# Low part of a weight slab: one GpSimd subtraction, or two of half the width

**Profile.** The page is one execution under the profiler, slowest core; times in us unless marked ns, Lnnn a source line. Parts: engine busy times, 40 slices in busy tenths (PEclk is TensorE's granted clock), DMA queues, the critical chain, the costliest instruction groups (busy, mean ns, idle before and its releaser), DMA issues.

```text
span 1958.0 us, 23221 instructions
## 1 busy us (share of the span) xinstructions
PE 1879.5 (96%) x8492; PEld 1504.4 (77%) x8492; DVE 892.4 (46%) x1274; ACT 710.9 (36%) x948; POOL 845.4 (43%) x391
## 2 busy tenths in 40 slices
PE   7999999998889799999999999998999999999996
PEld 6888888786777556878888888876887888888885
DVE  6222245325877734434222222277765575555313
ACT  6434322322222343224444422244434444444221
POOL 4444444384556512433444444342332444444441
PEclk9999999998999899999999999999999999999998
DMA  4332333242222211222323233231211222223331
GB/s 166 107 99 94 95 104 95 88 145 74 78 81 70 70 43 44 97 88 96 102 91 100 92 99 90 80 101 63 87 65 65 87 97 96 96 96 94 94 91 43
DMA packets 52528, 174.53 MB, mean 89 GB/s; under 512 B 6368, under 2 KB 6752, under 8 KB 52464
## 3 DMA queue, kind: packets, MB, share of 16 engines
q1 hardware_dynamic: 52320, 173.40, 27.5%
q10 hardware_dynamic: 144, 0.26, 0.1%
HBM read 166.56 MB, written 2.10 MB: 86 GB/s over the span
## 4 chain that ended last, share of the span: by engine, by line
PE 85%; DVE 10%; ACT 2%; issue 1%; POOL 1%; DMA 0%; SPq 0%; DVEq 0%; ACTq 0%; POOLq 0%
PE acc L1415 25%; PE acc L1417 25%; PE acc L1416 25%; PE acc L1459 1%; PE acc L1598 1%; PE acc L1461 1%; PE acc L1460 1%; PE aux L1574 1%; PE aux L1555 1%; ACT w_hi L616 1%; DVE bias L1135 1%; DVE ssum L939 1%; DVE tmp L948 1%; DVE small L1134 1%; DVE y_sq L948 1%
## 5 line engine op out<-in xcount | busy, mean ns | idle before, releaser
L539 POOL TENSOR_TENSOR w_lo<-w_raw,w_hi 128x1024 fp32r<-128x1024 f32 (+1 forms) x317 | 757.2, 2391 | 1065.8 <-ACT w_hi L616 1065.7
L1415 PE MATMUL acc<-u_hi,w_lo 128*128 128x512 f32 x1592 | 633.5, 398 | 15.5 <-DVE u_lo L931 8.5
L1416 PE MATMUL acc<-u_lo,w_hi 128*128 128x512 f32 x1592 | 626.0, 393 | 0.0
L1417 PE MATMUL acc<-u_hi,w_hi 128*128 128x512 f32 x1592 | 625.4, 393 | 0.0
L616 ACT ACTIVATE w_hi<-w_raw 128x1024 fp32r<-128x1024 f32 (+1 forms) x317 | 326.3, 1033 | 570.6 <-PE acc L1417 510.5
L1415 PEld LDWEIGHTS acc<-u_hi,w_lo 128*128 128x128 f32 x1592 | 301.5, 189 | 91.0 <-issue 17.3
L1416 PEld LDWEIGHTS acc<-u_lo,w_hi 128*128 128x128 f32 x1592 | 301.6, 189 | 64.9 <-issue 2.5
L1417 PEld LDWEIGHTS acc<-u_hi,w_hi 128*128 128x128 f32 x1592 | 301.0, 189 | 65.5 <-issue 0.8
L1415 PE MATMUL acc<-hid_hi,w_lo 128*128 128x512 f32 x528 | 208.2, 394 | 0.0
L1417 PE MATMUL acc<-hid_hi,w_hi 128*128 128x512 f32 x528 | 207.1, 392 | 0.0
L1416 PE MATMUL acc<-hid_lo,w_hi 128*128 128x512 f32 x528 | 205.0, 388 | 0.0
(11 more groups left out here) (272 smaller groups left out, 2093.6 us busy)
## 6 DMA issues: line engine op xcount, KB each, us to landing
w_raw<-in_w_up SPq DMA_DIRECT2D x132, 512.0 KB, 3.4
w_raw<-in_w_mix SPq DMA_DIRECT2D x69, 512.0 KB, 3.6
w_raw<-in_w_down SPq DMA_DIRECT2D x48, 512.0 KB, 3.5
w_raw<-in_w_gla SPq DMA_DIRECT2D x32, 512.0 KB, 3.4
w_raw<-in_w_down SPq DMA_DIRECT2D x24, 384.0 KB, 3.1
w_raw<-in_w_ple SPq DMA_DIRECT2D x10, 512.0 KB, 3.4
tmp<-tmp SPq DMA_DIRECT2D x36, 64.0 KB, 2.0
h<-in_xT SPq DMA_DIRECT2D x8, 256.0 KB, 5.4
```

What stands on the lines that cost most here:

```text
L539: pool.tensor_tensor(w_lo[:, slot, 0:width], w_raw[:, slot, 0:width], w_hi[:, slot, 0:width].bitcast(F32), ALU.subtract).then_inc(lo_ready, 1)
L1415: pe.matmul(o, w_lo[:, slot, columns], x_hi, start=first, stop=False)
L1416: pe.matmul(o, w_hi[:, slot, columns], x_lo, start=False, stop=False)
L1417: return pe.matmul(o, w_hi[:, slot, columns], x_hi, start=False, stop=last)
```

**Old kernel.**

- time, median of 3 runs: 1959.97 us (1959.41 to 1960.5)
- the profiled execution's own time, its span: 1959.74 us, 1958.0 us
- mean granted TensorE clock: 0.977 of full speed
- PE busy (matmul): 1879.5 us, 96% of the span
- POOL (GpSimd) busy: 845.4 us, 43%, 391 instructions
- DVE (VectorE) busy: 892.4 us, 46%
- ACT (ScalarE) busy: 710.9 us, 36%
- chain that ended last: PE 85%, DVE 10%, ACT 2%, issue 1%, POOL 1%
- all slab subtractions (L539): 317, 757.2 us busy, 1065.8 us idle before them, nearly all until ScalarE's `w_hi`

**Reference program.**

```python
def conv_ffn(x, w_up, conv_w, conv_b, w_down):
    s = x.shape[1]
    u = x @ w_up
    u_pad = jnp.pad(u, ((0, 0), (CONV_WIDTH - 1, 0), (0, 0)))
    u = sum(u_pad[:, j:j + s] * conv_w[j] for j in range(CONV_WIDTH)) + conv_b
    gate, up = jnp.split(u, 2, axis=-1)
    return (jax.nn.silu(gate) * up) @ w_down
```

**Change tried.** Each slab's subtraction is issued in pieces of at most 512 columns: two of 512 for a slab of 1024 columns, 512 and 256 for one of 768, 512 and 64 for the one of 576, and one for the one of 128. The semaphore `lo_ready` still rises once per slab, with the last piece.

```diff
             def lo_part(slot, width, count):
                 pool.wait_ge(hi_ready, count)
-                pool.tensor_tensor(w_lo[:, slot, 0:width], w_raw[:, slot, 0:width], w_hi[:, slot, 0:width].bitcast(F32),
-                                   ALU.subtract).then_inc(lo_ready, 1)
+                for at in range(0, width, SLAB // 2):
+                    part = slice(at, min(at + SLAB // 2, width))
+                    ins = pool.tensor_tensor(w_lo[:, slot, part], w_raw[:, slot, part], w_hi[:, slot, part].bitcast(F32), ALU.subtract)
+                ins.then_inc(lo_ready, 1)
```

**Outcome.** The edit hardly moved the run time (-0.42%).

With the slab subtractions in halves the kernel takes 1952.26 us (median of 5, 1950.1 to 1953.4) against 1959.97 before, 7.7 us less; the ratio is 0.9958, 95% interval 0.9947 to 0.997.

The account below looks back on a forecast made before the run. The prediction took TensorE to bound the kernel where the change acts. It added 0.5 us for three mixer-stage slabs and nothing elsewhere to 1959.97, forecasting 1960.5 us, range 1959.0 to 1963.0.

Parts of the forecast that it names:

- TensorE hardly waits for low parts: At TensorE's matmuls: a slab's low part is nearly always ready before it is asked for, so slightly later costs nothing.
- The price of one more instruction: On GpSimd, one added instruction for each of 316 slabs: 0.10 to 0.16 us each, 51 us of work at 0.16.
- three slabs of it on the chain of the mixer stage: Mixer stage, 621 to about 641 us: three slabs stand ahead of rotations that VectorE wants, adding 0.3 to 0.5 us.
- I add nothing elsewhere: Outside the mixer stage: GpSimd's added work falls into waiting time, so nothing is added to the kernel's time.
- the plus 0.5 us of the sum: Whole kernel: the mixer stage's 0.5 us added to 1959.97, about 1960.5 us.
- The way to slower: Mixer stage: second halves cost 0.67 us fixed, six slabs on the chain, 4.0 us, giving 1964.0; slower by over 0.2%: 0.11.

**Why the prediction was wrong.**

**The main cause.** GpSimd's subtractions hold up VectorE. An operation of VectorE with two operands in SBUF that comes while a subtraction runs starts its work only when that instruction ends; whole slabs of 2.4 us made it wait up to 2.24 us, halves up to 1.14. Before the change waits behind GpSimd came to 124 us of VectorE's recorded time, 117 of them behind slabs. Most of it costs nothing, since TensorE is busy meanwhile: with nearly all of the subtraction work taken away the kernel is 41 us shorter. But at the changes of stage VectorE's chains are what TensorE waits for. The halves cut TensorE's idle time from 78.5 to 72.8 us, and its busy time by 1.9 us, with the mean granted clock up from 0.977 to 0.981; that makes the 7.6 us between the two profiles. With the ten slabs of the gated embedding alone in halves, two VectorE operations fell from 5.66 to 2.39 us, TensorE's wait behind them from 3.9 to 2.4, and the kernel took 1957.1 us, 3.3 less than the 1960.4 of the kernel before beside it; with pieces of 256 columns it took 1945.4; with the subtractions cut to 64 columns, 1919.1. The length of a piece is not all: with pieces of 960 and 64 columns waits of 2.1 us stayed, and the kernel still took only 1954.7 us, as a boundary between two instructions lets a waiting operation through.

**TensorE hardly waits for low parts: right.** In both traces it waits for a slab's low part nowhere but at the start, if at all. A half that is ready later costs TensorE nothing directly. (With pieces of 256 columns there are three such waits, 10.8 us in all, 10.1 of them in the first 30 us.)

**The price of one more instruction, 0.10 to 0.16 us, and three slabs of it on the chain of the mixer stage, 0.3 to 0.5 us: right there, low elsewhere.** On that chain a slab took 2.55 us in halves against 2.40 whole, and the time from the first of these slabs to the VectorE operation that waited for GpSimd's queue was 640.96 - 620.99 = 19.97 us before and 637.46 - 617.07 = 20.39 after, 0.42 us more. Over the whole program GpSimd is 73 us busier, 0.23 us for each added instruction where 51 us in all were reckoned, as halves too wait for VectorE (1.28 us alone, 1.75 to 1.77 behind a `p_lo`); nobody waits for most of that. The queue is felt a second time, at 654 us, where TensorE waits for a rotation: 4.5 us became 6.9, as TensorE came earlier by more than GpSimd did.

**"I add nothing elsewhere": this step failed.** Outside the mixer stage the forecast put the effect at nothing, because TensorE hardly waits for GpSimd's results, and it took the longest waits of TensorE, those for vector work such as `u_lo`, as given. What VectorE waited for was not GpSimd's result but the end of its instruction. That stood in the trace before: `u_lo` averaged 1352 ns while an eviction of the same width that reads PSUM took 691, and a `p_lo` of 512 columns took 2.87 us. VectorE's 10% of the chain held some of this waiting; it is 8% after. Against the plus 0.5 us of the sum, the measured change of minus 7.7 leaves a missing term of about minus 8 us.

**The way to slower: did not come.** It was feared that a second half costs 0.67 us besides its columns; the 256-column pieces took 737 ns in all on average, the one of 64 columns 318, and a quiet pair of halves takes 2.55 us against 2.40.

**Where a reason stood.** The Trainium skill, "SBUF — State Buffer", section "Who interferes with whom", says that "A DVE instruction with two SBUF inputs contends with a GpSimd instruction that reads SBUF" and, under "SBUF: two separate sides", that whichever starts first keeps the shared ports for its whole instruction. The traces agree: both `p_lo` read two operands from SBUF and took 2855 and 2879 ns beside whole slabs and 684 to 693 at their shortest in the other runs, and the evictions from PSUM stayed at 691. By that rule the forecast would have had a reason to look for the missing term.

**What stays open.** How much of the gain is clock and how much is idle time differs from run to run of these variants: with pieces of 960 and 64 columns 2.2 us came from idle time and 3.9 from busy time, and one window of the mixer stage, 674 to 684 us, was granted 0.64 to 0.89 of the full clock in four of the eight profiles and 1.00 in the other four. So a sum over places is good to 2 or 3 us, and only the gated embedding's 3.3 us (1.6 to 5.3) were measured by themselves; the rest of the 7.7 is put down to the same cause by the traces, and by the variants that shorten every subtraction. How the 41 us split between VectorE's waits and GpSimd's queue was not separated.

**What to carry to other kernels.**

An engine whose results nobody waits for can still be on the path if its instructions block another engine's. Look for operations of one shape with widely spread durations, take the shortest as the work and the rest as waiting, and see whose instruction ends when the work begins. If it is a long one of an engine with time to spare, cut it into pieces: here an extra GpSimd instruction cost 0.15 us where it met no wait, and halves gave 7.7 us, quarters 14.9.

**What the runs showed of the hardware.**

Here VectorE and GpSimd took turns by instruction when both had operations queued: with four whole slabs in a row two `p_lo` took 2.86 and 2.88 us, one slab each, and with a short GpSimd instruction between the slabs one of the two passed at 693 or 746 ns. GpSimd waits likewise: in that row whole slabs took 2.84 and 2.85 us behind a `p_lo` and 2.38 to 2.41 otherwise. Some VectorE operations with one operand in SBUF wait too: a `tensor_scalar` of 128x2, 169 ns at its shortest, averaged 768 ns over eight before, and a copy of 128x512, 415 ns at its shortest, took up to 2231.

Lengthening one buffer by 40 columns per slot, which moves its slots and all buffers behind it, made TensorE's matmuls slower at the same granted clock: 432 instead of 443 in 100 us, 34 us over the program. Its cause is open.
